# First two attention projections taken from un-normed tokens, with the third norm applied where they leave PSUM

## The diff under test

The third norm's gain is one number per token, so a projection can be taken of the un-normed tokens and multiplied by it afterwards. `qs0` and `ks0` now multiply `XU`, the turned un-normed tokens times the scale in two parts; the shift rides along as two more columns (256 and 257). TensorE spreads the tokens' inverse roots over the partitions (`spread_root3`, into a free part of the banks of `qs0`), VectorE copies them to `RSB3`, multiplies each of the two units' halves by them (`qk_plain`), and ScalarE adds the shift column as a bias. For the other six units VectorE makes the normed `HF` from the same turned tokens and `RSB3`, and ScalarE and VectorE its two parts, four feature blocks before `qs0` is evicted and four behind it. X is turned once, and not a second time normed; the copies to `XTO` are made from those same four banks (`nb3`), last on VectorE. Turns of the first halves stand ahead of the last two parts of the gate product. Some semaphores are merged to make room, which is left out of the cut below.

```diff
@@ -307,8 +307,9 @@
         LA = [ar(2048 + 1536 * n, 1536, 4) for n in range(2)]
         LB = [ar(10240 + 1536 * n, 1536, 4) for n in range(2)]
         LT = [ar(8192 - 2048 * n, 1536, 4) for n in range(2)]
-        XN = ar(10240, 2048, 2)
         HF = ar(6144, 2048, 8)
+        XU = tuple(at(f"xu{p}", O_AR + 10240 + 2064 * p, 2064, F32R).rearrange("p (k n) -> p k n", k=8) for p in range(2))
+        DG3, RSB3 = ar(0, 256), ar(14368, 256)
         LOGS = at("logs", O_AR + 8192, 1536, F32R).rearrange("p (k n) -> p k n", k=4)
         LBL = [at(f"lbl{n}", O_AR + 10240 + 1536 * n, 1536, F32R).rearrange("p (k n) -> p k n", k=4) for n in range(2)]
         OU = at("ou", O_AR + 9728, 256, F32R)
...
@@ -857,56 +859,64 @@
             part(0, 1, False, True)
             part(1, 1, False, True)
             part(2, 1, True, True)
+            def turn_plain(tt, half):
+                w.wait_ge(x_ok, x3(2 * tt + half))
+                for k in range(4 * half, 4 * half + 4):
+                    b = bank_of["norm3", k // 2]
+                    o = (k % 2) * 256 + tt * 128
+                    if tt == 0 and k % 2 == 0:
+                        claim(b)
+                    mm = e.transpose(ps[b][:, o:o + 128], X[:, tt, k * 128:k * 128 + 128], ident)
+                mm.then_inc(w.up(xo_mm), 1)
+            def plain_part(kind, ks, start, stop):
+                u = units[first[kind]]
+                H, L = k8(SPH[u.n % NSP]), k8(SPLO[u.n % NSP])
+                for h in range(2):
+                    if start:
+                        b = bank((kind, h))
+                        claim(b)
+                        held.add(b)
+                    b = bank_of[kind, h]
+                    c = slice(h * 128, h * 128 + 128)
+                    w.wait_ge(lo_ok, 2 * u.n + h + 1)
+                    for k in ks:
+                        w.wait_ge(act_lo, part_at["plain3"] + k + 2)
+                        mm = product(ps[b][:, 0:258], H[:, k, c], L[:, k, c], XU[0][:, k, :], XU[1][:, k, :],
+                                     start and k == ks[0], stop and k == ks[-1])
+                    if stop:
+                        mm.then_inc(w.up(half_used), 1)
+                        free[b] = [(qkv_ok, qkv_at[kind])]
+            def spread_root3():
+                w.wait_ge(dg_ok, 4)
+                for tt in range(2):
+                    mm = e.matmul(ps[bank_of["qs0", tt]][:, 320:448], ones, DG3[:, 128 * tt:128 * tt + 128], start=True, stop=True)
+                mm.then_inc(w.up(xo_mm), 1)
+            nb3 = [bank(("norm3", n)) for n in range(4)]
+            held.update(nb3)
+            turn_plain(0, 0)
+            turn_plain(1, 0)
             part(3, 0, True, False)
             part(3, 1, True, True)
-            bb = gb
             for q in range(4):
-                free[bb[q]] = [(x_ok, x3(q))]
...
+                free[gb[q]] = [(x_ok, x3(q))]
+            held.difference_update(gb)
+            turn_plain(0, 1)
+            plain_part("qs0", range(4), True, False)
+            turn_plain(1, 1)
+            plain_part("qs0", range(4, 8), False, True)
+            spread_root3()
+            plain_part("ks0", range(8), True, True)
+            for n in range(4):
+                free[nb3[n]] = [(xo_ok, n + 1)]
             held.clear()
-            turn_at[0] = gb[0]
...
+            x_att = landed("norm3", 2)
             def qk(kind):
@@ -1047,8 +1057,7 @@
                 for h in range(2):
                     held.discard(bank_of["w_out_2", 2 * n + h])
-            for kind in ("qs0", "ks0", "qs1"):
-                qk(kind)
+            qk("qs1")
             sb_scores(0)
             qk("ks1")
             qk("qd0")
...
@@ -1633,39 +1642,52 @@
             take(first["ple_gate"] + 1)
             gate(2)
             take(first["ple_gate"] + 2)
+            def plain_high(half):
+                w.wait_ge(xo_mm, 2 * half + 2)
+                for k in range(4 * half, 4 * half + 4):
+                    e.activation(XU[0][:, k, 0:256], ps[bank_of["norm3", k // 2]][:, 256 * (k % 2):256 * (k % 2) + 256], ACTF.Copy,
+                                 scale=MC[:, 8 + k:9 + k]).then_inc(w.up(act_hi), 1)
+            w.wait_ge(mc_ok, 3)
+            e.activation(XU[0][:, :, 256:258], MC[:, 0:8].unsqueeze(2).broadcast_to((128, 8, 2)), ACTF.Copy)\
+                .then_inc(w.up(act_hi), 1)
+            plain_high(0)
             half_square(0, 0)
             half_square(1, 0)
-            def third_norm():
+            w.wait_ge(mean_mm, 2)
+            e.dma_start(WR.rearrange("p k n -> p (k n)"), I["wr"]).then_inc(d_wr, 16)
+            def last_gate():
                 half_square(0, 1)
                 gate(3)
-                warm(ACTF.Sqrt)
...
             gate(1)
             assert begun[0] + 1 == next_split(first["ple_gate"] + 3)
-            split_one(third_norm)
...
+            split_one(last_gate)
+            warm(ACTF.Sqrt)
+            half_root(0)
+            plain_high(1)
+            half_square(1, 1)
+            half_root(1)
+            for tt in range(2):
+                w.wait_ge(rv_ok, 6 + tt)
+                e.activation(DG3[:, 128 * tt:128 * tt + 128], ident, ACTF.Copy, scale=ss3[:, tt:tt + 1]).then_inc(w.up(dg_ok), 1)
+            def norm3_high(k):
+                w.wait_ge(hf_ok, k + 1)
+                e.activation(XB[0][:, k, :], HF[:, k, :], ACTF.Identity, bias=MC[:, k:k + 1]).then_inc(w.up(act_hi), 1)
+            def qk_plain(kind):
+                for h in range(2):
+                    j = 2 * (kind == "ks0") + h
+                    w.wait_ge(rv_ok, 2 * j + 11)
+                    e.activation(QK[kind[:2]][:, h, :], ps[bank_of[kind, h]][:, 0:256], ACTF.Identity, bias=QB[:, j:j + 1])\
+                        .then_inc(w.up(qkv_ok), 1)
             def qk(kind):
@@ -1740,8 +1762,15 @@
                 e.activation(XAO[kind][0][:, 2 * g:2 * g + 2, :], k2(ps[bank_of[kind + "v", g]]), ACTF.Copy)\
                     .then_inc(w.up(act_hi), 1)
-            for kind in ("qs0", "ks0", "qs1"):
-                qk(kind)
+            take(first["qs0"])
+            for k in range(4):
+                norm3_high(k)
+            qk_plain("qs0")
+            take(first["ks0"])
+            for k in range(4, 8):
+                norm3_high(k)
+            qk_plain("ks0")
+            qk("qs1")
             take(first["ks1"])
             sb_soft(0)
...
@@ -2210,47 +2239,66 @@
                 e.tensor_tensor(X[:, tt, c], X[:, tt, c], v, ALU.add).then_inc(w.up(x_ok), 1)
-            def old(tt):
...
+            def plain_low(half):
+                for k in range(4 * half, 4 * half + 4):
+                    w.wait_ge(act_hi, part_at["plain3"] + 2 * (k // 2) + 3)
+                    own()
+                    e.scalar_tensor_tensor(out=XU[1][:, k, 0:256], in0=ps[bank_of["norm3", k // 2]][:, 256 * (k % 2):256 * (k % 2) + 256],
+                                           scalar=MC[:, 8 + k:9 + k], in1=XU[0][:, k, 0:256], op0=ALU.mult, op1=ALU.subtract)\
+                        .then_inc(w.up(act_lo), 1)
             gated_embedding(0)
             gated_embedding(2)
+            w.wait_ge(act_hi, part_at["plain3"] + 1)
+            own()
+            e.tensor_tensor(XU[1][:, :, 256:258], MC[:, 0:8].unsqueeze(2).broadcast_to((128, 8, 2)), XU[0][:, :, 256:258],
+                            ALU.subtract).then_inc(w.up(act_lo), 1)
+            plain_low(0)
             w.wait_ge(nsq_ok, 10)
             own()
             e.tensor_scalar(sse3, ss6.rearrange("p (t h) -> p t h", t=2)[:, :, 0], 1.0 / D, EPS, ALU.mult, ALU.add)\
                 .then_inc(w.up(rv_ok), 1)
             gated_embedding(1)
             gated_embedding(3)
-            w.wait_ge(nsq_ok, 12)
...
+            plain_low(1)
+            for tt in range(2):
+                w.wait_ge(nsq_ok, 12 + 2 * tt)
+                invert(ss3[:, tt:tt + 1], rv_ok)
+            w.wait_ge(xo_mm, 5)
+            for tt in range(2):
+                own()
+                e.tensor_copy(RSB3[:, 128 * tt:128 * tt + 128], ps[bank_of["qs0", tt]][:, 320:448]).then_inc(w.up(rv_ok), 1)
+            def norm3(ks):
+                for k in ks:
+                    own()
+                    e.scalar_tensor_tensor(out=HF[:, k, :], in0=ps[bank_of["norm3", k // 2]][:, 256 * (k % 2):256 * (k % 2) + 256],
+                                           scalar=MC[:, 8 + k:9 + k], in1=RSB3, op0=ALU.mult, op1=ALU.mult).then_inc(w.up(hf_ok), 1)
+                for k in ks:
+                    w.wait_ge(act_hi, part_at["norm3"] + k + 1)
+                    own()
+                    e.scalar_tensor_tensor(out=XB[1][:, k, :], in0=HF[:, k, :], scalar=MC[:, k:k + 1], in1=XB[0][:, k, :],
+                                           op0=ALU.add, op1=ALU.subtract).then_inc(w.up(act_lo), 1)
+            def qk_plain(kind):
+                for h in range(2):
+                    j, v = 2 * (kind == "ks0") + h, ps[bank_of[kind, h]]
```

(111 more changed lines are left out.)

## The program it belongs to

```python
h = h + jax.nn.sigmoid(h @ w_ple_gate[i]) * (p[i] @ w_ple[i])        # end of the first block
...
mod = cond @ w_ada[layer] + b_ada[layer]
shift_mix, scale_mix, gate_mix, shift_ffn, scale_ffn, gate_ffn = jnp.split(mod, 6, axis=-1)
h = _modulate(_rmsnorm(x, g_mix[layer]), shift_mix, scale_mix)       # h * (1 + scale) + shift
qkv = h @ w_in[layer]
q_d, k_d, v_d, q_s, k_s, v_s = jnp.split(qkv, ...)
o_dil, o_sb = dilated_mixture(q_d, k_d, v_d), stick_breaking_attention(q_s, k_s, v_s)
mixed = concatenate([_rmsnorm(o_dil, g_dil_out), _rmsnorm(o_sb, g_sb_out)])
x = x + gate_mix * (mixed @ w_out[layer])
...  # norm, routing, 32 experts, final norm
```

## Where the time went without the edit

| | before |
|---|---|
| time, median of 3 runs | 1091.93 us (1091.67 to 1092.04) |
| span of the profiled execution | 1089.9 us |
| busy: TensorE matmul, weight load | 996.9 us (91%), 736.4 us (68%) |
| busy: VectorE, ScalarE, GpSimd | 528.6 us (48%), 391.9 us (36%), 498.4 us (46%) |
| chain that ended last | PE 65%, DMA 25%, DVE 6%, ACT 3%, issue 1% |

### One profiled run, no edit

How to read it: one execution, slowest core, us unless ns; L and a number is a source line. 1 busy time by engine, 2 the same in 40 slices (tenths; PEclk the granted TensorE clock), 3 DMA queues, 4 the chain that set the end, 5 groups by cost and what they waited for, 6 DMA issues and landing times.

```text
span 1089.9 us, 16602 instructions
## 1 busy us (share of the span) xinstructions
PE 996.9 (91%) x6894; PEld 736.4 (68%) x6894; DVE 528.6 (48%) x980; ACT 391.9 (36%) x559; POOL 498.4 (46%) x210
## 2 busy tenths in 40 slices
PE   7999999999999999999899999999959687859777
PEld 6989988788788888888798895544425243424333
DVE  1998896655367776214358554333213122212114
ACT  7345455554474544446597441000000000000003
POOL 5987699879498887888666510000000000000000
PEclk9999999999999999999999999999989898989889
DMA  9745455546469999638443889999999999999996
GB/s 380 281 166 185 148 201 192 173 190 267 173 232 396 362 362 373 263 116 325 144 155 116 351 347 416 429 425 428 425 429 425 434 427 424 431 426 426 431 422 255
DMA packets 36655, 341.96 MB, mean 314 GB/s; under 512 B 4065, under 2 KB 4449, under 8 KB 6114
## 3 DMA queue, kind: packets, MB, share of 16 engines
q1 hardware_dynamic: 35280, 337.82, 77.6%
q10 hardware_dynamic: 1298, 3.05, 0.7%
HBM read 339.81 MB, written 1.05 MB: 313 GB/s over the span
## 4 chain that ended last, share of the span: by engine, by line
PE 65%; DMA 25%; DVE 6%; ACT 3%; issue 1%; POOL 0%; DVEq 0%; SPq 0%; ACTq 0%
DMA body<-in_gu 21%; PE ps L552 15%; PE ps L554 15%; PE ps L553 15%; PE ps L1201 6%; PE ps L1243 4%; DMA body<-in_dn 4%; PE ps L1232 2%; PE ps L1182 1%; PE ps L734 1%; ACT sph L1334 1%; DVE ar L2314 1%; DVE ar L2308 1%; PE ps L1220 1%; PE ps L787 0%
## 5 line engine op out<-in xcount | busy, mean ns | idle before, releaser
L2607 POOL TENSOR_TENSOR spl<-raw,sph 128x1024 fp32r<-128x1024 f32 x204 | 496.4, 2466 | 139.5 <-ACT sph L1334 139.3
L1334 ACT ACTIVATE sph<-raw 128x1024 fp32r<-128x1024 f32 x204 | 208.3, 1055 | 109.1 <-PE ps L554 91.1
L2615 POOL TENSOR_SCALAR body<-body,SM 128x512 f32<-128x512 f32 x1 | 1.6, 1567 | 447.9 <-DVE SM L1874 447.9
L1826 ACT ACTIVATE ar<-ps 64x256 f32<-64x256 f32 x32 | 12.1, 377 | 332.9 <-PE ps L1201 332.9
L552 PE MATMUL ps<-sph,xbh 128*128 128x512 f32 x304 | 119.6, 394 | 0.4 <-DVE ar L2281 0.4
L554 PE MATMUL ps<-sph,xbl 128*128 128x512 f32 x304 | 118.5, 390 | 0.0
L553 PE MATMUL ps<-spl,xbh 128*128 128x512 f32 x304 | 118.4, 389 | 0.0
L1243 PE MATMUL ps<-ar,ar 128*128 128x512 f32 x240 | 111.6, 608 | 0.0
L552 PE MATMUL ps<-xah,sph 128*128 128x256 f32 x320 | 92.1, 288 | 0.4
L1919 DVE SCALAR_TENSOR_TENSOR ps<-ar,COL,ps 128x256 f32<-128x256 f32 x232 | 92.1, 482 | 0.0
L553 PE MATMUL ps<-xal,sph 128*128 128x256 f32 x320 | 90.5, 283 | 0.0
(11 more groups left out here) (343 smaller groups left out, 1753.6 us busy)
## 6 DMA issues: line engine op xcount, KB each, us to landing
raw<-in_stream SPq DMA_DIRECT2D x127, 1024.0 KB, 5.7
body<-in_gu SPq DMA_DIRECT2D x11, 4096.0 KB, 47.3
body<-in_dn SPq DMA_DIRECT2D x15, 2048.0 KB, 45.7
body<-in_gu SPq DMA_DIRECT2D x10, 2048.0 KB, 25.5
body<-in_gu SPq DMA_DIRECT2D x14, 1024.0 KB, 10.6
body<-in_dn SPq DMA_DIRECT2D x12, 1024.0 KB, 11.9
tops<-in_gu SPq DMA_DIRECT2D x6, 2048.0 KB, 39.9
tops<-in_dn SPq DMA_DIRECT2D x4, 2048.0 KB, 47.8
```

Source lines behind the costliest of these rows:

```text
L1334: e.activation(u.half(SPH[u.n % NSP], h), u.half(RAW[u.slot], h), ACTF.Copy).then_inc(w.up(hi_ok), 1)
L1826: e.activation(HS[x % 2][0:64, :], ps[bank_of["gu", x]][0:64, 0:256], ACTF.Silu).then_inc(w.up(hsa_ok), 1)
L2607: e.tensor_tensor(u.half(SPLO[u.n % NSP], h), u.half(RAW[u.slot], h), u.half(SPH[u.n % NSP], h), ALU.subtract).then_inc(w.up(lo_ok), 1)
```

## Forecast, written ahead of the run

It took `qs1`'s wait for VectorE's row (14.3 us from 527, to about 541) as the bound; one unit of 5.8 us plus 1.7 us put the scores at about 548.5, 4 to 5 us later, giving 1096.0 us, range 1091.0 to 1099.0.

## On the chip

Run time went up by 0.94%.

The changed kernel took 1102.41 us (median of 4 runs, 1101.58 to 1102.85) and the kernel before 1091.99 us in the same session: a ratio of 1.0094, with a 95% interval of 1.0082 to 1.0107, or 10.4 us more. The span of the profiled execution grew from 1089.9 to 1100.8 us.

The account below looks back on a forecast made before the run.

Parts of the forecast that it names:

- Slower, by the wait of `qs1` for the fourth copy, and handed on in full: TensorE between `ks0` and `qs1`: about 8 us idle until the fourth copy to `XTO`; scores 4 to 5 us later, passed on.
- `qs0` would begin near 518 and the roots be spread near 527: Start of the first unit on TensorE: sixteen normed turns (1.97 us) removed, `qs0` near 518, roots near 527, `ks0` ending near 533.
- VectorE then has 14.3 us of work, to about 541: VectorE from 527: root copies 0.6 us, PSUM products 4.7, low parts 3.5, root products 2.4, residual's copies 3.08; `qs1` waits for all.
- The clock would cost 1.7 us again: TensorE after idling before `qs1`: the granted clock falls again, adding 1.7 us to one unit of 5.8 us.
- the strongest way to the other side: VectorE overlaps better, `qs1` has a bank at once: starts near 536, ends near 542, kernel about 1089.5 us; faster by over 0.2%: 0.14.

## Afterwards

### Why the prediction was wrong in size and right in kind

The change made the kernel 10.4 us slower (1091.99 to 1102.41 us). The main cause is a PSUM bank: `qs1`, the first unit that uses the normed tokens, was given the last of the four banks that hold the turned un-normed tokens, and VectorE reads those out to the residual (`XTO`) only at the end of everything else that the change put on it. TensorE stood idle for 14.17 us, with VectorE's copies as the releaser. With `qs1` moved to another bank, and nothing else, the kernel took 1094.79 us: 7.6 of the 10.4 us. In that kernel TensorE waits 4.46 us for a low part on VectorE's longer row. With the rounding of the unit `ks1` on ScalarE moved behind the normed high parts as well, another 1.2 us came back (1093.57 us). How the last 1.5 us divide between the row, the clock behind the waits and the rest of the kernel is not shown.

Point by point:

- *Slower, by the wait of `qs1` for the fourth copy, and handed on in full.* Right. The bank was counted out of the rotation before the run, and the run with another bank shows it to be the main cause. A delay of 10.97 us at the first scores is 10.9 us at the end of the profiled span.
- *`qs0` would begin near 518 and the roots be spread near 527.* Right: 517.43, and VectorE's copies of the roots begin at 526.62.
- *VectorE then has 14.3 us of work, to about 541.* This is the step that failed: the row took 19.9 us, from 526.62 to 546.48, mainly because the prediction left out what GpSimd does to operations with both operands in SBUF. The products and copies were well sized (two root copies 0.6 us, eight products 4.1 against 4.7, the residual's copies 2.9 against 3.1, the two units' evictions 2.7 against 2.4). The eight low parts were put at 3.5 us and took 8.4. The prediction took half the time of one of 512 columns from the kernel before, 0.43 us; one takes 0.48 and starts 0.58 after the one ahead, and three of the eight were held up by GpSimd's subtractions for 1.18, 0.85 and 1.90 us, 3.9 us in all. The mean from which it priced them hid a hold-up: of the four of 512 columns one took 1.08 us, beginning at 523.95 while GpSimd subtracted until 524.49, and the others 0.69. Another 0.75 us went to a wait for ScalarE, which rounded the unit `ks1` ahead of the second four high parts. With only that rounding moved behind them, three of those four low parts took 0.48 us each and one still 2.38, ending 0.28 us behind GpSimd's operation; TensorE's wait shrank to 12.69 us, and the kernel's time, 1101.97 us, is not clearly different.
- *The clock would cost 1.7 us again.* Too little: it was 0.51 for 5.85 us and not 0.50 for 3.3, and `qs1` took 8.55 us where a unit takes 5.75, so 2.8 us.
- *With a bank at once and VectorE's work overlapping better, the scores would begin near 542 and the kernel take about 1089.5 us* (the strongest way to the other side). By its own terms that sum gives 1089.8: 1091.9 less the 2.1 us from 544.11 to 542. With `qs1` in another bank the last low part was there at 542.25 and not near 537, and the scores began at 546.90.

The two errors of size, 5.5 us in the row and 1.1 in the clock, make 6.6 us, which is the whole distance from the scores as predicted (about 548.5 us) to the scores as measured (555.08). The range of 1091 to 1099 us left no room for a row of work made longer by another engine. The way it went and the wait behind it were no luck: both were worked out ahead, and both were measured.

With both mended, the bank and the order of the rounding, the kernel took 1093.57 us, 1.0013 of the kernel before (1.0003 to 1.0022). So nothing was gained even then: the first two projections are done 6.0 us earlier, but the low parts that the third one needs are complete only at 540.70 us, where the kernel before had its own at 527.42, and TensorE waits 4.3 us and runs part of `qs1` at the lower clock.

### What to carry to other kernels

When a tile is kept in PSUM for a second, later reader, count the rotation of the banks forward to the next writer: that writer waits for the last reader, however little the reader matters. Price a row of work on VectorE not by its instructions alone but by what GpSimd does at the same time, if both operands lie in SBUF; here eight instructions of 0.48 us took 8.4 us with the gaps between them, 3.9 us of it in three hold-ups. A mean over a few instructions can hide such a hold-up, so take their single times. And before work is moved off one chain, see which engine's row takes it up, and where that row ends.

### What the runs showed that was not expected

- Low parts (128x256, both operands in SBUF) that began while GpSimd subtracted ended 0.28 us behind GpSimd's operation: at 538.46 and 540.95 against 538.18 and 540.66 in the changed kernel. One of 128x512 in the kernel before ended 0.54 us behind (525.03 against 524.49). A subtraction of only 128x16, from 510.69, took 1.64 us, with GpSimd busy from 507.54 to 514.66; it ended at 512.33, just behind the start of GpSimd's next subtraction (512.25).
- The granted clock can drop far behind the stage that was changed. With the rounding of `ks1` later, the scores began 2.4 us earlier, but 16 matmuls at the routing, 110 us on, took 3.48 us and not 2.02, at a granted clock of 0.73 in their 5 us (660 to 665). In the changed kernel the clock was 1.00 there; the kernel before had a drop of its own, to 0.50, from 649.2 to 650.7, just ahead of these matmuls. What decides it is not shown, and the kernel's time did not differ measurably.
